# A hybrid sparse-attention layer on eight cores: query rows of x taken transposed from the host, row norms applied when projections are read, and block selection ahead of the residual

### What is the reference?

```python
h = rms_norm(x, norm_gain)                       # x * rsqrt(mean(x*x) + 1e-6) * gain
proj = h @ w_in                                  # all heads' columns at once
q_n, kc, vc, ks, vs, kw, vw, gate_logits, z_n, q_d, k_d, v_d, qi, ki, wi, z_d = split_columns(proj)
# group A (8 heads): compressed blocks, 16 selected blocks of 64 keys, window of 512
o_cmp, p_cmp = compressed_branch(qn, kc_cmp, vc_cmp)
sel_idx = selection_indices(p_cmp)               # top 16 blocks by the mass of p_cmp
o_sel = selected_branch(qn, ks_r, vs, sel_idx)
o_win = window_branch(qn, kw_r, vw)
o_nsa = (g0 * o_cmp + g1 * o_sel + g2 * o_win) * silu(z_n)
# group B (8 heads): the 256 keys with the highest indexer score
score = sum_h relu(qi_h . ki) * wi_h
o_dsa = attention over top_k(score, 256) * silu(z_d)
y = x + concat(o_nsa, o_dsa) @ w_out
```

### What does the change do?

Two parts. First, the rows of a core's own query tiles come a second time from the host, transposed (`xT_own`). GpSimd only casts them to bf16, straight into `hT_b`, the operand of the query projections. The Square on ScalarE, the norm on GpSimd, the eight transposes on TensorE and the copy of them on ScalarE (job "xT") are gone. The row norms, which the first stage computes for all 32 tiles, are kept in `RS`; the 16 of the own tiles (times 1, -1 and 0.5) are in `RSx` and are applied as the scale of the ScalarE instructions that read qi, q and z out of PSUM. The cast waits for the z matmuls of the tile before, which read `hT_b`. In the opening the cast of tile 1 stands behind both query norms of tile 0. Second, on VectorE, from tile 5 on, `select(i)` comes before `residual(i - 2)`.

```diff
 def front_pieces(j):
-    return [("xT", j, 0, LAST), ("qi", j, 0, LAST)], [...]
+    return [("qi", j, 0, LAST)], [...]
...
-                e.dma_start(out=xt[:], in_=x_own[j * 128:(j + 1) * 128, :]).then_inc(d_x2, 16)
+                e.dma_start(out=xt[:], in_=xT_own[j, :, :]).then_inc(d_x2, 16)
...
-                if kind == "xT":
+                if kind == "qi":
                     e.wait_ge(g_xn, j + 1)
-                    transpose_job((kind, j, w), [xn_b[:, c * 128:(c + 1) * 128] for c in range(8)])
-                elif kind == "qi":
-                    e.wait_ge(a_F, READ["xT", j, 0])
                     project_job((kind, j, w), 0, hT_b, wQb, 2048, 284, 1)
...
-            def x_front(j):
-                e.wait_ge(d_x2, 16 * (j + 1))
-                if j >= 1:
-                    e.wait_ge(p_F, JOB["xT", j - 1, 0] + 1)
-                if j > TANH_FROM:
-                    e.wait_ge(v_z, j - TANH_FROM)
-                act(xn_b, xt[:], AF.Square, accum_out=st_b[:, 0:1]).then_inc(a_x2, 1)
...
-                    act(zt.rearrange("p (a b) -> p a b", b=512), FF[:], AF.Tanh, scale=0.5)
+                    act(zt.rearrange("p (a b) -> p a b", b=512), FF[:], AF.Tanh, scale=RSx[:, 2, j:j + 1])
...
-                if kind == "xT":
-                    act(hT_b, T, AF.Copy).then_inc(a_F, 1)
-                elif kind == "qi":
+                rs = RSx[:, 0, j:j + 1]
+                if kind == "qi":
...
-                    act(kqi[:].rearrange("p a b -> p (a b)"), B[:, 0:256], AF.Copy)
-                    act(G[j % 3][:], B[:, 256:280], AF.Exp, scale=-1.0)
+                    act(kqi[:].rearrange("p a b -> p (a b)"), B[:, 0:256], AF.Copy, scale=rs)
+                    act(G[j % 3][:], B[:, 256:280], AF.Exp, scale=RSx[:, 1, j:j + 1])
...
-                    act(kq[w][:].rearrange("p a b -> p (a b)"), B, AF.Copy).then_inc(a_F, 1)
+                    act(kq[w][:].rearrange("p a b -> p (a b)"), B, AF.Copy, scale=rs).then_inc(a_F, 1)
...
+            own = RS[:].rearrange("p (i k) -> p i k", k=2)[:, :, 1]
+            e.wait_ge(v_rx, NT)
+            for n, factor in enumerate((1.0, -1.0, 0.5)):
+                ts(RSx[:, n, :], own, factor, None, ALU.mult).then_inc(v_rs, 1)
...
             for i in range(NQ):
-                if i >= 2:
+                ahead = i + 1 >= SUMS_FROM
+                if i >= 2 and not ahead:
                     residual(i - 2)
                 if i >= 1:
                     global_factors(i - 1)
...
                     select(i, SC)
+                    if ahead:
+                        residual(i - 2)
                     local_factors(i)
...
-            def x_norm(j):
-                e.wait_ge(a_x2, j + 1)
+            def cast_x(j):
                 e.wait_ge(d_x2, 16 * (j + 1))
-                ordered(e.tensor_scalar(out=st_b[:, 1:2], in0=st_b[:, 0:1], scalar1=1.0 / 1024.0, scalar2=EPS, op0=ALU.mult, op1=ALU.add))
-                ordered(tt(st_b[:, 2:3], st_b[:, 1:2], mhalf[:, 0:1], ALU.pow))
-                e.tensor_scalar(out=xn_b, in0=xt[:], scalar1=st_b[:, 2:3], scalar2=None, op0=ALU.mult).then_inc(g_xn, 1)
+                if j >= 1:
+                    e.wait_ge(p_F, JOB["z", j - 1, 0] + 1)
+                if j > TANH_FROM:
+                    e.wait_ge(v_z, j - TANH_FROM)
+                e.tensor_copy(out=hT_b.rearrange("p a b -> p (a b)"), in_=xt[:]).then_inc(g_xn, 1)
...
-            x_norm(0)
+            cast_x(0)
             query_gains(0)
             q_norm(0, 0)
-            x_norm(1)
             q_norm(0, 1)
+            cast_x(1)
...
+        m["xT_own"] = np.ascontiguousarray(x[b][rows].reshape(NQ, 128, 8, 128).transpose(0, 3, 2, 1)).reshape(NQ, 128, 1024)
```

More of the change, by code:

```diff
@@ L84 @@
 SUMS_FROM = 6
[L88 to L91, removed]
 FILL = {}
@@ L111, in front_pieces @@
 def front_pieces(j):
-    return [("xT", j, 0, LAST), ("qi", j, 0, LAST)], [(k, j, w, part) for k in "qz" for w in range(2) for part in range(LAST + 1)]
+    return [("qi", j, 0, LAST)], [(k, j, w, part) for k in "qz" for w in range(2) for part in range(LAST + 1)]
 FRONT = [front_pieces(0), front_pieces(1)]
@@ L275, in build @@
     x_own = din("x_own", [NQ * 128, 1024])
+    xT_own = din("xT_own", [NQ, 128, 1024])
     wK_d = din("wK", [128, 8, 1088])
@@ L330, in build @@
         qrs = sbuf(es, "qrs", [128, 2, 8])
-        st_b = sbuf(es, "st1b", [128, 4])
+        RS = sbuf(es, "RS", [128, NT])
+        RSx = sbuf(es, "RSx", [128, 3, NQ])
         G = [sbuf(es, "G%d" % k, [128, 24]) for k in range(3)]
@@ L378, in build @@
         xh = sbuf(es, "xhb", [128, 2048], BF16)
-        xn_b = xh[:, 0:1024]
         hT_b = xh[:, 1024:2048].rearrange("p (a b) -> p a b", b=128)
@@ L474, in build @@
         a_KcT = sem("a_KcT")
-        a_x2 = sem("a_x2")
+        v_rs = sem("v_rs")
         a_exp = sem("a_exp")
@@ L996, in _ @@
                 elif kind != "kcs":
-                    if (kind, j) == ("xT", 0):
+                    if (kind, j) == ("qi", 0):
                         e.wait_ge(a_hT1, NT)
-                    elif (kind, j) == ("qi", 0):
                         e.wait_ge(v_KT, NT)
@@ L1050, in scale_x @@
                 e.wait_ge(v_rx, t + 1)
-                act(xn_a[k][:], xt_a[t % 3][:], AF.Copy, scale=st_a[k][:, 2:3]).then_inc(a_xn1, 1)
+                act(xn_a[k][:], xt_a[t % 3][:], AF.Copy, scale=RS[:, t:t + 1]).then_inc(a_xn1, 1)
             def copy_hT(t):
@@ L1143, in read_out_job @@
                 if kind == "z" and j >= TANH_FROM:
-                    act(zt.rearrange("p (a b) -> p a b", b=512), FF[:], AF.Tanh, scale=0.5)
+                    act(zt.rearrange("p (a b) -> p a b", b=512), FF[:], AF.Tanh, scale=RSx[:, 2, j:j + 1])
                     e.wait_ge(g_xn, j + 1)
-                    act(xt[:].rearrange("p (a b) -> p a b", b=512), FF[:], AF.Copy, scale=0.5).then_inc(a_F, 1)
+                    act(xt[:].rearrange("p (a b) -> p a b", b=512), FF[:], AF.Copy, scale=RSx[:, 2, j:j + 1]).then_inc(a_F, 1)
                     return
@@ L1150, in read_out_job @@
                         e.wait_ge(g_mix, j - 2)
-                    act(Zs[j % 3][:].rearrange("p (a b) -> p a b", b=512), FF[:], AF.Silu).then_inc(a_F, 1)
+                    act(Zs[j % 3][:].rearrange("p (a b) -> p a b", b=512), FF[:], AF.Silu, scale=RSx[:, 0, j:j + 1]).then_inc(a_F, 1)
                     return
                 T, B = FT[BANK[key]], FF[:, BANK[key], :]
-                if kind == "xT":
-                    act(hT_b, T, AF.Copy).then_inc(a_F, 1)
-                elif kind == "qi":
+                rs = RSx[:, 0, j:j + 1]
+                if kind == "qi":
                     if j >= 2:
@@ L1162, in read_out_job @@
                         e.wait_ge(v_cB, j - 2)
-                    act(kqi[:].rearrange("p a b -> p (a b)"), B[:, 0:256], AF.Copy)
-                    act(G[j % 3][:], B[:, 256:280], AF.Exp, scale=-1.0)
-                    act(wi[j % 2][:], B[:, 280:284], AF.Copy).then_inc(a_F, 1)
+                    act(kqi[:].rearrange("p a b -> p (a b)"), B[:, 0:256], AF.Copy, scale=rs)
+                    act(G[j % 3][:], B[:, 256:280], AF.Exp, scale=RSx[:, 1, j:j + 1])
+                    act(wi[j % 2][:], B[:, 280:284], AF.Copy, scale=rs).then_inc(a_F, 1)
                 elif kind == "q":
@@ L1201, in evict @@
                 act(OA[kind][i % len(OA[kind])][:], OO[:, :, 0:4 * WIDTH[kind]], AF.Copy).then_inc(a_ev, 1)
-            e.wait_ge(p_xT1, NT)
-            x_front(0)
+            e.wait_ge(v_rs, 3)
             for kind, j, w, part in OPENING:
@@ L1219, in _ @@
                     read_out_pieces([(kind, j, w, part)])
-                    if (kind, j, w, part) == ("q", 0, 1, LAST):
-                        x_front(1)
             compressed_done(e)
@@ L1243, in _ @@
                 read_out_pieces(READS.get(s, ()))
-                if s in X_FRONT:
-                    x_front(X_FRONT[s])
             evict(*STEPS[-1][0:2])
@@ L1278, in rms @@
                 e.wait_ge(a_rms, t + 1)
-                e.reciprocal(out=st_a[t % 2][:, 2:3], in_=st_a[t % 2][:, 1:2]).then_inc(v_rx, 1)
+                e.reciprocal(out=RS[:, t:t + 1], in_=st_a[t % 2][:, 1:2]).then_inc(v_rx, 1)
             def key_squares(t):
@@ L1769, in _ @@
                     if i + 2 < NQ:
-                        x_norm(i + 2)
+                        cast_x(i + 2)
                     sums_done(e, i + 1)
```

### Where does the old version spend its time?

How to read it: one execution, slowest core, us unless ns; L and a number is a source line. 1 busy time by engine, 2 the same in 40 slices (tenths; PEclk the granted TensorE clock), 3 DMA queues, 4 the chain that set the end, 5 groups by cost and what they waited for, 6 DMA issues and landing times.

```text
span 1467.4 us, 35536 instructions; the slowest of 8 cores (1460.5 to 1467.4 us)
## 1 busy us (share of the span) xinstructions
PE 1164.4 (79%) x10816; PEld 615.1 (42%) x10984; DVE 1017.6 (69%) x1700; ACT 1120.4 (76%) x1435; POOL 740.7 (50%) x899
## 2 busy tenths in 40 slices
PE   2776676766677767888889898988989889888896
PEld 1444454532333333434444444443434434445443
DVE  2666666328868888878777778695977949769601
ACT  2777774355567767788888889888898988889786
POOL 2468775577777658657564545452715327020200
PEclk9899997887788999999999999999999999999899
DMA  7577663320011010010000000101010010000001
GB/s 230 154 173 178 178 172 110 113 63 20 20 49 36 15 49 31 6 49 18 33 29 22 31 19 18 33 18 33 2 49 2 18 33 2 18 17 2 30 6 40
DMA packets 37763, 77.56 MB, mean 53 GB/s; under 512 B 6864, under 2 KB 16080, under 8 KB 37200
## 3 DMA queue, kind: packets, MB, share of 16 engines
q1 hardware_dynamic: 37584, 75.27, 18.2%
HBM read 66.87 MB, written 8.39 MB: 51 GB/s over the span
## 4 chain that ended last, share of the span: by engine, by line
PE 46%; ACT 17%; issue 13%; DVE 11%; POOL 6%; DMA 6%; ACTq 1%; SPq 0%; DVEq 0%; POOLq 0%
PE p_pp L710 24%; PE p_ff L710 12%; ACT s_ET L1036 8%; PE p_oo L710 7%; DVE s_junk L1457 5%; DMA s_wst<-wQ 3%; ACT s_RR L1036 2%; PE p_ff L713 2%; ACT s_xhb L1036 2%; POOL s_wQb L1629 2%; DMA s_xta<-x_all 2%; POOL s_ktmp2a L1636 1%; DVE s_kbufa L1256 1%; ACT s_junk L1036 1%; POOL s_ktmpb L1657 1%
## 5 line engine op out<-in xcount | busy, mean ns | idle before, releaser
L1036 ACT ACTIVATE s_ET<-p_pp 128x1024 bf16<-128x1024 f32 x644 | 645.5, 1028 | 115.8 <-PE p_pp L710 102.2
L1457 DVE TENSOR_SCALAR_CACHE_REDUCE s_junk<-s_SC,s_thr 128x512 uint8<-128x512 f32 (+14 forms) x165 | 429.7, 2604 | 18.0 <-DVE s_thr L1261 0.6
L710 PEld LDWEIGHTS p_oo<-s_Vaug,s_ET 128*128 128x128 bf16 x4960 | 230.9, 99 | 171.4 <-issue 58.6
L710 PE MATMUL p_oo<-s_Vaug,s_ET 128*128 128x65 bf16 x4960 | 259.2, 196 | 14.5 <-ACT s_OcmpA L1036 9.5
L710 PE MATMUL p_pp<-s_QMT,s_KT 128*128 128x512 bf16 x509 | 158.3, 387 | 31.8 <-ACT s_ET L1036 22.3
L710 PE MATMUL p_ff<-s_wQb,s_xhb 128*128 128x512 bf16 (+1 forms) x598 | 156.1, 373 | 33.0 <-ACT s_xhb L1036 19.4
L710 PE MATMUL p_pp<-s_i,s_negd 128*128 128x512 bf16 x497 | 160.6, 398 | 7.8 <-issue 7.3
L1657 POOL TENSOR_TENSOR s_OselA<-s_OselA,s_cfB 128x512 f32<-128x512 f32 x15 | 15.8, 1054 | 290.5 <-DVE s_SC L1402 204.3
L710 PE MATMUL p_pp<-s_QdT,s_KT 64*128 64x512 bf16 x544 | 110.0, 399 | 13.1 <-ACT s_RR L1036 4.0
L1261 DVE TENSOR_SCALAR s_thr<-s_thr,s_widths 128x1 f32<-128x1 f32 x330 | 80.5, 244 | 36.3 <-DVE s_junk L1457 0.5
L1256 DVE TENSOR_TENSOR s_xr<-p_ff,s_xr 128x512 f32<-128x512 f32 x32 | 21.9, 688 | 101.9 <-PE p_ff L710 101.9
(11 more groups left out here) (206 smaller groups left out, 2151.7 us busy)
## 6 DMA issues: line engine op xcount, KB each, us to landing
s_xta<-x_all SPq DMA_DIRECT2D x32, 512.0 KB, 5.4
s_wst<-wQ SPq DMA_DIRECT2D x32, 291.5 KB, 4.3
s_wst<-w SPq DMA_DIRECT2D x32, 256.0 KB, 3.8
s_xt<-x_own SPq DMA_DIRECT2D x16, 512.0 KB, 3.7
s_xr<-x_own SPq DMA_DIRECT2D x16, 512.0 KB, 3.6
y<-s_xr SPq DMA_DIRECT2D x15, 512.0 KB, 2.8
s_wst<-wO SPq DMA_DIRECT2D x16, 256.0 KB, 3.2
s_csa<-cs_all SPq DMA_DIRECT2D x32, 64.0 KB, 1.9
```

Source lines behind the costliest of these rows:

```text
L710: return e.matmul(out, lhsT=lhsT, rhs=rhs, start=start, stop=stop, skip_group_check=True)
L1036: return e.activation(out=out, in_=in_, func=func, **kw)
L1457: e.tensor_scalar(out=junk8[:, 0:n], in0=SC[:, 0:n], scalar1=thr[:, 0:1], scalar2=None, op0=ALU.is_ge, op1=ALU.add, accum_out=thr[:, 1:2]) ...
```

### What were the times without the change?

| | |
|---|---|
| time, median of 3 runs | 1467.67 us (1466.75 to 1469.01) |
| profiled execution | 1468.9 us; span of the slowest core 1467.4 us, of the eight 1460.5 to 1467.4 us |
| TensorE matmul, busy | 1164.4 us (79%) |
| ScalarE, busy | 1120.4 us (76%) |
| VectorE, busy | 1017.6 us (69%) |
| GpSimd, busy | 740.7 us (50%) |
| chain that ended last | TensorE 46%, ScalarE 17%, issue 13%, VectorE 11%, GpSimd 6%, DMA 6% |

### Did it help?

Run time stayed within half a per cent, up by 0.41%.

| | before | after |
|---|---|---|
| time, median | 1469.01 us (7 runs) | 1476.53 us (7 runs) |
| ratio, 95% interval | | 1.0041 (1.0025 to 1.0057) |
| ScalarE busy, core 2 between 560 and 1376 us | 707.78 us | 686.50 us |
| span of core 2 in the profiled execution | 1462.3 us | 1469.2 us |

The kernel became slower, by 0.4%, though ScalarE is busy for less time and TensorE has eight transposes fewer in each tile.

What follows compares the result with a forecast made beforehand. TensorE and ScalarE were taken to bound three wide stretches, VectorE's threshold search tiles 2 to 6. Savings of 21 us from removed work and 4 us from the order gave 25 us less, 1443 us, range 1427 to 1460.

Steps and rivals of the forecast that it cites:

- The front: ScalarE, TensorE and GpSimd work removed per tile: at most 2.2 us, 35 us in 16 tiles, about 60% remaining, 21 us.
- The order: VectorE, selection before the residual: up to 2.4 us in the few tiles VectorE bounds, 4 us in all.
- The wait of 2.38 us before the residual's second half: VectorE's residual waited 2.38 us for its matmuls; selection, run first, was to gain up to that per VectorE-bound tile.
- the tiles that the term was for: Around tiles 2 to 6, where VectorE's threshold search was taken to end last; 4 us in all.
- Nothing once TensorE bounds: Selection before the residual on VectorE was to be worth nothing in tiles where TensorE bounds.
- The way to the other side: Cast waiting for gate matmuls, residual holding the score sums' bank: TensorE stalls 3 us in ten tiles, 1475 us; slower 0.07.
- The other half of that sentence: The cast writes the transposed buffer itself, so must wait for previous gate matmuls; part of the 1475 us case.

### Why was the prediction wrong?

The forecast was 1443 us, 25 us less; the change measured 7.5 us more (1476.53 against 1469.01 us). The single parts were measured against runs of before with a median of 1470.2 us. Starts, stands and chains are those of core 2 unless another is named.

**The main cause.** The residual was moved behind block selection on VectorE. The residual is also what empties the two PSUM banks of the output projection, and the next index score sums want those banks. TensorE takes its matmuls in the order of its program, so it stood until the residual was done, and ran nothing else meanwhile: 3.56 us in tile 5, 16.4 us in eight tiles, and 2.6 us more before the last selection mask is transposed. The score sums came late, and with them the threshold search: in tile 5 the way from one mask (the last step of a search) to the first reduction of the next search took 21.70 us; with the old order and the same front it took 16.85 us, before 17.67 us. That this is the cause was shown by runs: with the new order taken out and the new front kept the kernel took 1448.9 us; with the new order alone 1486.6 us against 1470.2 us of before; and with all real work in the old order but the banks released only behind selection, 1505.3 us. The order cost 27.6 us where the new front (x taken transposed, norms applied at the readings) saved 21.3 us.

**Step by step.**

- *The front: 2.2 us a tile at most, about 60% of it left, 21 us.* Right in direction and in size: the front alone saved 21.3 us (1448.91 against 1470.2 us). The 60% was a guess that no row supports, so that the number fits within 0.3 us is luck. Two terms moved in opposite ways inside it. The cast took 1037 ns where up to 2855 ns had been allowed; and the readings that now take their scale from memory became longer, a q reading 686 ns after 597 ns in the mean.
- *The order: up to 2.4 us in the tiles that VectorE bounds, 4 us in all.* This is the step that failed, by sign and by 31.6 us (4 us gained were forecast, 27.6 us lost were measured). The wait of 2.38 us before the residual's second half was read as time that selection could fill. But in that time VectorE waited for a matmul that TensorE had still to do, and right behind it TensorE had the score sums to do. Selecting first moves the residual's end by the length of selection: in tile 5 to 578.94 us, against 571.93 us with the old order and the same front, and TensorE, which had left its last matmul at 575.64 us, could only stand. Moreover the new front had already removed that wait in this tile: with the old order and the new front both halves run without a wait from 570.66 us on. And the tiles that the term was for were not there: before, the search was on the chain of waits only where it ends in masks 3 and 4 (431 to 514 us), ahead of the first tile with the new order, and in the last one (1299 to 1366 us). The forecast had read the start of VectorE's next work behind the mask of tile 5 as a sign that the search bounds that tile; the chain does not run through it.
- *Nothing once TensorE bounds.* Wrong too. With the new order only from tile 8 on the kernel took 1462.2 us, 13.3 us more than without it. The stands of TensorE, 12.8 us there, were lost time. Nor was VectorE far behind: its share of the chain of waits of the slowest core was 11% before and 20% with the new front and the old order. In the changed kernel the searches that end in masks 10, 11 and 12 (865 to 1087 us) stand on the chain, where before none between masks 4 and 15 did: with the new order the late tiles wait for VectorE too.
- *The way to the other side.* It was named: the residual behind selection holds the bank that the next score sums need, 3 us of stalled TensorE in ten tiles, 1475 us. The first stands were of that size (3.56, 3.21 and 3.26 us), in the later tiles they were 0.4 to 2.5 us. It was given a chance of 7%, though the trace of before supported it better than the gain: from its first reduction to its last comparison, selection takes 6.3 us there (578.85 to 585.13 us), and it was put ahead of a release for which TensorE waits. That 1475 us lies so near to the measured 1476.5 us is in part chance: the stands came to 19.0 us and not to 30 us, and what the rest is made of was not separated. The other half of that sentence, the cast that waits for the gate matmuls, did no visible harm: with it and the old order the kernel took 1448.9 us, inside the forecast range. The cast's wait alone was not tested.

**What the clock adds.** The granted clock between 560 and 800 us was 0.92 in the changed kernel, 0.97 with the order put back and 0.99 before. A stand of 3.2 to 3.6 us was followed by matmuls at half the rate (1.86 us for four, 1.02 at full clock), so the second and third score sums came late as well: the waits of VectorE for score sums between 560 and 1400 us grew to 117.5 us, from 76.3 us with the order put back and 70.0 us before. The Trainium skill, in "TensorE: Matmul & The Clock Gate", Part 1, says "the default state is throttled, and activity releases the throttle"; the rows agree, with 1.00 in the 4 us before the stand in tile 5 and 0.50 in the 4 us from 580 us on. But not every drop comes from the new order: in the same tile the clock was 0.61 between 572 and 576 us with the order put back, behind a wait of 2.51 us for ScalarE, and 0.76 before. Held against the time that TensorE stood, the new order from tile 8 on cost 13.3 us with 12.8 us of standing (six stands in the late tiles and one before the last transposes of a selection mask), but the new order from tile 5 on 27.6 us with 19.0 us, and the banks held through selection 56.4 us (1505.26 - 1448.91) with 39.0 us. The excess goes with the lower clock (between 800 and 1376 us 0.96 with the banks held, 0.99 with the order put back); how much of it is the clock and how much the order of things behind it was not separated.

**Why the whole is worse than the sum of its parts.** The order alone cost 16.4 us, on top of the new front 27.6 us. With the new front TensorE stood 19.0 us for the residual, with the order alone 14.3 us. By the marks of core 2 most of the difference arises in the late tiles: from mask 5 to mask 8 the order costs 15.5 us with the new front and 11.7 us without, from mask 8 to mask 15 11.4 us with it and 2.5 us without. The stands in the late tiles, without the last one, are 6.3 us with the new front and 2.5 us without. That the leaner front makes TensorE arrive earlier at the held bank, and so stand longer, is argued from this and was not isolated.

### What carries over to other kernels?

Before an instruction is moved on an engine that seems to wait, look up what it releases, not only what it waits for: a reader of a PSUM bank that is moved back by some microseconds can stop whoever writes that bank next for as long (here 5.6 us of selection put ahead of it made TensorE stand up to 3.6 us), and here TensorE brought everything behind it along. Price a swap by the release that it delays, and test two independent parts of a change one by one: here a gain of 21 us was hidden under a loss of 28.

### What did the runs show of the hardware?

- GpSimd's plain cast of 128x1024 from f32 to bf16 took 1037 ns; the same tile with a multiplication by a per-partition factor had taken 2855 ns.
- A ScalarE reading whose scale is a column in memory took longer than one with a constant, in the mean 686 after 597 ns for 128x512 and 1114 after 1024 ns for 128x1024. The Trainium skill, in "ScalarE: Activation LUTs", under "What ACT_TABLE_LOAD costs", gives about 93 ns for each such operand; the 89 and 90 ns here agree.
- The length of a stand alone does not tell whether the clock falls: behind a stand of 1.57 us at 1097.36 in the changed kernel four matmuls took 1.87 us, while behind one of 2.47 us at 928.04 they took 1.02 us.

```profile
928.04 1.02 PE L704 MATMUL p_ff<-s_junk,s_signs 128*128 128x512 bf16 x4 [2.47 <-DVE s_xr L1232]
```

```profile
1097.36 1.87 PE L704 MATMUL p_ff<-s_RR,s_signs 128*128 128x512 bf16 x4 [1.57 <-DVE s_xr L1232]
```
